# Band masks of dilated attention tiles moved from mask matmuls to ScalarE writes, and attention outputs turned by DMA transposes

**Trace summary.** One profiled execution on the slowest core, in us unless ns is written; L12 is line 12 of the kernel. 1 busy time (PEld: TensorE's weight loads), 2 busy tenths in 40 slices (PEclk: granted clock), 3 DMA queues, 4 the chain that ended last, 5 costly groups with the idle time before them and its releaser, 6 DMA issues.

```text
span 2120.7 us, 38237 instructions; the slowest of 8 cores (2113.2 to 2120.7 us)
## 1 busy us (share of the span) xinstructions
PE 2024.4 (95%) x12692; PEld 1026.1 (48%) x12692; DVE 1046.7 (49%) x1728; ACT 827.2 (39%) x1488; POOL 763.5 (36%) x684
## 2 busy tenths in 40 slices
PE   5899999999999999999988999999999999999997
PEld 2456665444444444444445666644444444444443
DVE  5735585334445443334586546743443534443347
ACT  4477855424223111111436786552242311111124
POOL 3514463423422333333245435434242333333321
PEclk9899999999999999999999999999999999999999
DMA  8111115634431222222232111274443122222214
GB/s 222 31 32 17 18 20 157 131 63 82 78 75 38 40 41 40 40 40 40 95 98 37 26 18 31 69 183 85 75 75 64 36 40 41 41 40 41 40 23 157
DMA packets 21740, 133.62 MB, mean 63 GB/s; under 512 B 2480, under 2 KB 4656, under 8 KB 14320
## 3 DMA queue, kind: packets, MB, share of 16 engines
q0 software_dynamic: 12816, 85.99, 23.0%
q1 hardware_dynamic: 8736, 45.19, 6.2%
HBM read 200.37 MB, written 16.78 MB: 102 GB/s over the span
## 4 chain that ended last, share of the span: by engine, by line
PE 83%; DVE 8%; issue 5%; ACT 2%; DMA 1%; POOL 1%; DVEq 0%; SPq 0%; POOLq 0%; ACTq 0%
PE ps L1144 21%; PE ps L1153 20%; PE ps L1115 15%; PE ps L1135 5%; PE ps L1126 4%; PE ps L987 4%; PE ps L1055 4%; PE ps L1012 3%; PE ps L1093 2%; PE ps L962 1%; DVE tmpA L1259 1%; PE ps L998 1%; DVE hT L1242 1%; DVE xT_sb L1270 1%; DMA xT_sb<-xT 1%
## 5 line engine op out<-in xcount | busy, mean ns | idle before, releaser
L1347 DVE TENSOR_TENSOR xT_sb<-ps,xT_sb 128x512 f32<-128x512 f32 (+1 forms) x584 | 398.0, 683 | 538.4 <-PE ps L1153 411.8
L1414 POOL TENSOR_TENSOR oT<-oT 128x512 bf16<-128x512 bf16 x256 | 273.8, 1070 | 629.6 <-ACT oT L1229 629.5
L1153 PE MATMUL ps<-oT,wr 128*128 128x512 bf16 (+1 forms) x2080 | 467.1, 378 | 10.3 <-DVE xT_sb L1347 6.3
L1144 PE MATMUL ps<-hT,wr 128*128 128x512 bf16 x2048 | 454.4, 379 | 1.3 <-DVE hT L1242 1.3
L1229 ACT ACTIVATE oT<-ps 128x512 bf16<-128x512 f32 x256 | 152.8, 597 | 646.7 <-PE ps L1144 643.5
L1210 ACT ACTIVATE xT_sb<-ps 128x512 bf16<-128x512 f32 (+1 forms) x624 | 326.7, 547 | 184.5 <-PE ps L1047 47.2
L1115 PE MATMUL ps<-hT,wr 128*128 128x512 bf16 x1536 | 363.1, 379 | 0.5 <-ACT xT_sb L1189 0.4
L1153 PEld LDWEIGHTS ps<-oT,wr 128*128 128x128 bf16 x2080 | 203.3, 98 | 254.5 <-issue 22.6
L1144 PEld LDWEIGHTS ps<-hT,wr 128*128 128x128 bf16 x2048 | 200.4, 98 | 243.1 <-issue 2.2
L1115 PEld LDWEIGHTS ps<-hT,wr 128*128 128x128 bf16 x1536 | 149.7, 98 | 180.4 <-issue 2.9
L987 PE MATMUL ps<-hT,wr 128*128 128x512 bf16 x768 | 219.0, 392 | 12.8 <-DVE tmpA L1259 5.1
(11 more groups left out here) (110 smaller groups left out, 1986.5 us busy)
## 6 DMA issues: line engine op xcount, KB each, us to landing
wr<-wstream POOLq DMA_DIRECT2D x42, 1024.0 KB, 8.4
wr<-wstream POOLq DMA_DIRECT2D x32, 960.0 KB, 8.0
wr<-wstream POOLq DMA_DIRECT2D x11, 768.0 KB, 7.1
xT_sb<-xT SPq DMA_DIRECT2D x16, 512.0 KB, 19.7
xT_sb<-xT SPq DMA_DIRECT2D x4, 2048.0 KB, 13.4
xspill<-xT_sb SPq DMA_DIRECT2D x4, 2048.0 KB, 7.0
xT_sb<-xspill SPq DMA_DIRECT2D x4, 2048.0 KB, 12.4
outT<-xT_sb SPq DMA_DIRECT2D x12, 512.0 KB, 2.8
```

What stands on the lines that cost most here:

```text
L1144: m = e.matmul(banks[s["bank"]][:, :], lhsT=wU[:, kc, s["j"] * 128:(s["j"] + 1) * 128], rhs=hT[:, kc, s["tt"] * 512:(s["tt"] + 1) * 512], ...
L1153: m = e.matmul(banks[s["bank"]][:, 0:s["n"]], lhsT=wD[:, jj, s["co"] * 128:(s["co"] + 1) * 128], rhs=uT[s["ui"]][:, jj, s["off"]:s["off"] ...
L1347: e.tensor_tensor(out=dst, in0=banks[s["bank"]][:, 0:n], in1=dst, op=ALU.add).then_inc(sem["x"], C.up("x", i))
L1414: e.tensor_tensor(out=uT[s["ui"]][:, s["j"], :], in0=r, in1=r, op=ALU.mult).then_inc(sem["u"], C.up("u", i))
```

**Timings so far.**

| | before |
|---|---|
| time, median of 3 runs | 2123.39 us |
| time of the profiled execution | 2122.23 us |
| span in the profile, slowest core | 2120.7 us (cores 2113.2 to 2120.7 us) |
| TensorE (PE) busy | 2024.4 us, 95% |
| VectorE (DVE) busy | 1046.7 us, 49% |
| ScalarE (ACT) busy | 827.2 us, 39% |
| GpSimd (POOL) busy | 763.5 us, 36% |
| share of PE in the chain that ended last | 83% |

**Reference program.**

```python
for l in range(2):
    h = rms_norm(x, g_mix)
    z = h @ w_in                          # q, k, v of A and B, q of M, three gate blocks
    # A: dilated sliding windows, 3 groups of 2 heads, (window, dilation) = (128,1), (512,4), (2048,16)
    #    within a residue class: query block i sees key blocks i-1 and i, under this band
    i, j = arange(128)[:, None], arange(256)[None, :]
    s = where((j >= i) & (j <= i + 128) & ~first_block, q @ k.T, -inf)
    o_a = softmax(s) @ v                  # the groups are mixed by their softmax denominators
    # B: 6 heads, causal, own block of 256 and the 3 best past blocks by q . mean(k)
    # M: 4 heads over rms_norm(mem) @ w_mkv, without a mask
    y = sum(sigmoid(gate_i) * (o_i @ P_i) for i in (A, B, M))
    x = x + y @ w_out
    x = x + square(relu(rms_norm(x) @ w_up)) @ w_down
return rms_norm(x, norm_final)
```

**Patch.** The mask matmul of the dilated tiles is dropped. A new step, `premask`, has ScalarE copy the mask into the tile's PSUM bank two tiles ahead of its score matmuls, which then all accumulate onto it. In the A phases the S banks are therefore taken two tiles early, for M tiles as well. The turn matmuls and their ScalarE copies are dropped too: the sync engine's queue issues one DMA transpose of a 128x512 output buffer to oT for each. `mixp` waits for the last transpose of each of the four output buffers.

```diff
     def turn(f):
-        b, bfree = bank["S"].take()
-        s = add("turn", bank=b, bfree=bfree, **f)
-        left["ob"][f["ob"]] = (("turn", s["id"]),)
-        bank_left[b] = (("ocp", s["id"]),)
+        s = add("turn", **f)
+        left["ob"][f["ob"]] = turned[f["ob"]] = (("turned%d" % f["ob"], s["id"]),)
...
+        masked = deque()
+        def to_come(t):
+            b, bfree = bank["S"].take()
+            masked.append((b, bfree))
+            if t["br"] == "A":
+                s = add("premask", t=t, bank=b, bfree=bfree)
+                masked[-1] = (b, (("premask", s["id"]),))
+        early = tiles[0]["br"] == "A"
+        if early:
+            to_come(tiles[0])
+            to_come(tiles[1])
         for i in range(len(tiles) + LOOK):
...
+            if early and i + 2 < len(tiles):
+                to_come(tiles[i + 2])
             if i < len(tiles):
                 t = tiles[i]
-                b, bfree = bank["S"].take()
+                b, bfree = masked.popleft() if early else bank["S"].take()
...
-        fin = ("ocp", last["turn"][1])
+        fin = sum(turned.values(), ())
...  (TensorE)
                         for j, sub in enumerate(t["subs"]):
-                            e.matmul(..., start=j == 0, stop=False, skip_group_check=True)
-                        m = e.matmul(bk[:, 0:n], lhsT=ident, rhs=caus4 if d == 16 else pair[:, 0:n], start=False, stop=True, skip_group_check=True)
+                            m = e.matmul(..., start=False, stop=j == len(t["subs"]) - 1, skip_group_check=True)
...
-                elif k == "turn":
-                    w.wait_ge("fin", s["fin"])
-                    w.all_of(s["bfree"])
-                    for j in range(4):
-                        m = e.matmul(banks[s["bank"]][:, j * 128:(j + 1) * 128], lhsT=obuf[s["ob"]][:, j, :], rhs=ident, start=True, stop=True)
-                    m.then_inc(sem["turn"], C.up("turn", i))
...  (ScalarE)
+                elif k == "premask":
+                    n, bk = s["t"]["n"], banks[s["bank"]]
+                    w.all_of(s["bfree"])
+                    if s["t"]["d"] == 16:
+                        o, a = bk[:, :].rearrange("p (a t) -> p a t", a=4), caus4
+                    else:
+                        o, a = bk[:, 0:n], pair[:, 0:n]
+                    e.activation(out=o, in_=a, func=AF.Copy).then_inc(sem["premask"], C.up("premask", i))
...
-                elif k == "turn":
-                    w.wait_ge("turn", i)
-                    e.activation(out=oT[:, s["chunk"], s["tok0"]:s["tok0"] + 512], in_=banks[s["bank"]][:, :], func=AF.Copy).then_inc(sem["ocp"], C.up("ocp", i))
...  (sync engine)
+                elif k == "turn":
+                    name = "turned%d" % s["ob"]
+                    w.wait_ge("fin", s["fin"])
+                    e.dma_start_transpose(out=oT[:, s["chunk"], s["tok0"]:s["tok0"] + 512].rearrange("p (j t) -> p j t", j=4),
+                                          in_=obuf[s["ob"]][:].rearrange("p j d -> p (j d)")).then_inc(sem[name], C.up(name, i, 16))
```

More of the change, by code:

```diff
@@ L150 @@
     matmul = activation = tensor_tensor = tensor_scalar = scalar_tensor_tensor = wait_ge
-    tensor_copy = memset = dma_start = tensor_reduce = max = then_inc = reciprocal = stream_shuffle = wait_ge
+    tensor_copy = memset = dma_start = tensor_reduce = max = then_inc = reciprocal = stream_shuffle = dma_start_transpose = wait_ge
 class Waits:
@@ L490, in plan @@
     turns = deque()
-    obs = {}
+    obs, turned = {}, {}
     tick = [0]
@@ L726, in plan @@
                     pr = add("mixp", l=l, half=half, c=c, t2=t2, i=i, wi=wi, bank=b, bfree=bfree, rn=rn, ti=ti, sg=s["id"],
-                             fin=fin if i > 0 else afin[half * 2 + t2])
+                             fin=fin if i > 0 else (afin[half * 2 + t2],))
                     bank_left[b] = (("prod", pr["id"]),)
@@ L860, in plan @@
     return steps
-PE_SEMS = ("stat", "mk", "mv", "qk", "v", "score", "pv", "route", "bt", "qm", "gate", "mixp", "wo", "up", "down", "turn")
-ACT_SEMS = ("warm", "sqr", "ln", "rstd", "mk0", "mvt", "vt", "exp", "aln", "aexp", "qa", "qmc", "sig", "relu", "ocp")
+PE_SEMS = ("stat", "mk", "mv", "qk", "v", "score", "pv", "route", "bt", "qm", "gate", "mixp", "wo", "up", "down")
+ACT_SEMS = ("warm", "premask", "sqr", "ln", "rstd", "mk0", "mvt", "vt", "exp", "aln", "aexp", "qa", "qmc", "sig", "relu")
 DVE_SEMS = ( "h", "mk1", "shuf", "cosm", "qk1", "acc", "fin", "afin", "kmr", "kmb", "gsb", "top", "pick", "prod", "x", "outmul", "frec")
 POOL_SEMS = ("eps", "ropefill", "own0", "own", "ones0", "kmb0", "kmz", "vmones", "bt0", "vones", "sinm", "qk0", "y1", "y", "u")
-DMA_SEMS = ("w0v", "cb", "gcol", "memload", "rope", "stored", "aug_set0", "aug_set1", "augz1", "augz2")
+DMA_SEMS = ("w0v", "cb", "gcol", "memload", "rope", "stored", "aug_set0", "aug_set1", "augz1", "augz2", "turned0", "turned1", "turned2", "turned3")
 def build_nc():
@@ L1044, in pe_program @@
                         for j, sub in enumerate(t["subs"]):
-                            e.matmul(bk[:, sub["col"]:sub["col"] + sub["nq"]], lhsT=key[:, sub["st"]:sub["st"] + 127 * d + 1:d],
-                                     rhs=q[:, sub["qp"]:sub["qp"] + sub["nq"]], start=j == 0, stop=False, skip_group_check=True)
-                        m = e.matmul(bk[:, 0:n], lhsT=ident, rhs=caus4 if d == 16 else pair[:, 0:n], start=False, stop=True, skip_group_check=True)
+                            m = e.matmul(bk[:, sub["col"]:sub["col"] + sub["nq"]], lhsT=key[:, sub["st"]:sub["st"] + 127 * d + 1:d],
+                                     rhs=q[:, sub["qp"]:sub["qp"] + sub["nq"]], start=False, stop=j == len(t["subs"]) - 1, skip_group_check=True)
                     elif t["br"] == "B":
@@ L1122, in pe_program @@
                     k0, nk = ((0, 1), (1, 3), (4, 2))[s["i"]]
-                    w.wait_ge(*s["fin"])
+                    w.all_of(s["fin"])
                     w.all_of(s["bfree"])
```

**Outcome.** The edit hardly moved the run time (-0.34%).

The change makes the kernel 0.34% faster: 2116.09 us median (2112.77 to 2119.77, 7 runs) against 2122.53 us (2121.86 to 2124.9, 7 runs), a ratio of 0.9966 with a 95% interval of 0.9956 to 0.9976, about 7 us. The forecast was 19 us.

The account below looks back on a forecast made before the run. TensorE was taken to bound the kernel nearly everywhere, in the attention phases too. From 2123.4 us, less 25 us of dropped matmuls, plus 6 us for VectorE waits and A phase starts, came about 2104 us, range 2091 to 2123 us.

Parts of the forecast that it names:

- The dropped matmuls: On TensorE: 80 mask matmuls (16.4 us) and 160 turn matmuls (8.8 us) go, together 25 us.
- What VectorE gives back: In the A phases: VectorE is the next limit, so PE waits for it more often, 5 us over both layers.
- the room for the copies: On ScalarE: about half busy, it takes on 80 mask copies, loses 40 output copies; two tiles of lead cover latency.
- about 1 us lost at the starts of the A phases: First masks stand behind the last exponentials of the phase before on ScalarE, perhaps about 1 us over six starts.
- The transposes: 40 DMA transposes, 5 MB in all, each with several tiles of time before its buffer is wanted, expected off the path.
- the strongest way to a slower kernel: Transposes hold sync queue or DMA engines tens of microseconds, buffers come late: about 2150 us; slower by over 0.2%: 0.13.

**Why the prediction had the direction right and the size wrong.**

- **The dropped matmuls.** The prediction put 80 mask matmuls at 16.4 us and 160 turn matmuls at 8.8 us, 25 us in all. PE's busy time fell by 25.7 us. This term holds.
- **What VectorE gives back: the step that failed.** The prediction put the new waits for VectorE in the A phases at 5 us over both layers. The A phases, from the first dilated score to the first projection matmul, gave only 4.5 us of the 20.4 us of matmuls dropped in them (101.7 to 99.7 us and 101.8 to 99.3 us), so 15.9 us came back, 8.8 us of it as new waits for VectorE in the list of PE's waits. VectorE, full where the matmuls were dropped, is the main cause of the measured outcome. The argument had taken VectorE's share from two stretches of 20 us, with 15.0 and 17.3 us busy, as if 13% to 25% of it were free. In stretches of 10 us it was 9.57, 9.60, 9.60 and 9.77 us busy before the change: while the rotary products of the next phase are made, VectorE sets the pace, so PE waits for it in most of the time that the dropped matmuls had taken. The test: 9.5 us per layer taken from VectorE there (a part of the rotary adds left out) brought the changed kernel from 2116.1 to 2098.2 us, nearly one for one over two layers, but the kernel before only to 2114.4 us. The distance between the two grew from 6.4 to 16.2 us; of these 9.8 us more, the A phases show 7.5.
- **Why VectorE is full.** Part of its busy time is waiting for GpSimd. A rotary add of 64x512 in plain form took 0.69 us on VectorE where GpSimd did not hold it up, and 1.25 us where a GpSimd instruction had 0.70 us still to run (more in the last section); in strided form the shortest took 1.05 us. The 16 adds in the A phases of layer 0, 8 of either form, took 19.1 us before the change; at 0.69 and 1.05 us it would be 13.9 us. By this estimate some 5 of VectorE's 72 busy us there are such waits. No run moved GpSimd's work away, so what that would give PE is not measured.
- **Order on VectorE.** PE waited for single instructions, such as the add of a finished tile that frees its bank, which VectorE began only behind rotary products issued ahead of them. The Trainium skill, in "PSUM — Partial Sum Buffer", section "Engine vs sequencer instructions", says that the VectorE queue is strictly first in, first out. The trace agrees: a matmul that started at 318.24 us had waited 0.95 us for such an add, and VectorE had run a rotary add from 315.62 us for 1.22 us and then, from 316.88 us for 1.10 us, the add that PE needed.
- **ScalarE.** The prediction gave it the room for the copies, with about 1 us lost at the starts of the A phases. PE waited 1.7 us per layer for mask copies, 3.4 us in both. With the copies cut to 64 columns, which took 25.8 us of work from ScalarE, the A phases shortened by 0.7 to 0.8 us per layer. The room was there; the waits for the copies cost some 2 us more than said.
- **The transposes.** They were expected off the path, and the strongest way to a slower kernel was that they would hold the queue for tens of microseconds. Each landed in 2.4 us at the median (8.0 us the longest), and the kernel with the transposes alone, with the mask matmuls kept, took 2118.5 us against 2123.4 us. The Trainium skill, in "Advanced Engine Details and Errata", section "X-Bar Transpose (TRN2)", says that such transposes are as fast as regular DMAs. The trace agrees for this size: a transpose of 128 KB landed in 2.4 us, a plain load of 192 KB on the same queue in 2.9 us.
- **A term that was missing.** The turns had each taken a bank of the score ring, 20 per layer. Without them the first score tile of layer 1 gets a bank that is still being read, and waits 8.05 in place of 4.67 us. Moving the ring on by two places, to where it stood before, took 3.4 us off that start and 2.0 us off the stretches together, too little to show in the kernel's time. The prediction did not look at what else moves when a step stops taking from a ring.

Together, by the stretches: 25 us of matmuls, less 15.9 us in the A phases and about 1.4 us in the B phases of layer 1. That leaves 8 us, which the median core spans show (2117.7 to 2109.2 us on one die), and the ratio of the times says 7. Of the 15.9 us, 8.8 us are waits for VectorE and 3.4 us waits for mask copies by the list of waits (twice the values of layer 0). The other 3 to 4 us were not tracked down. With VectorE's adds cut in both kernels 7.5 of the 15.9 us came back; VectorE was still 9.3 to 9.6 of 10 us busy in three stretches of the changed kernel then, so this is no upper bound on what it holds.

**What to carry to other kernels.**

Before a matmul is priced at its full length, read the busy shares of the other engines at a grain near the length of a work phase, 5 to 10 us here. VectorE was 72 of 102 us busy in an A stretch, but that was four blocks of 10 us at 96% and a rest at half load. Where another engine is full, what the bounding engine drops turns into a wait; the cheap proof is to take the same work off the full engine in both kernels and to see whether the distance between them grows. Look also at the spread of one instruction's durations: where the same add took 0.69 us in one place and 1.25 us in another, the busy time held a wait for another engine. When a step leaves a ring of buffers, work out which buffer the next users get, above all at the seams between phases.

**What the runs showed of the hardware that had not been expected.**

A VectorE add of two f32 tiles of 64 partitions in SBUF to bf16 took 1.03 to 1.25 us on average at 512 columns, and still 0.51 us at 32 columns and 0.64 us at 128 columns in a strided form. So a cut to a sixteenth of the columns saved little more than half. The groups of the changed kernel with the cut, core 0:

```profile
L1283 DVE TENSOR_TENSOR xT_sb<-tmpA,tmpB 64x512 bf16<-64x512 f32 x32 | 39.7, 1250 | 0.9
...
L1283 DVE TENSOR_TENSOR xT_sb<-tmpA,tmpB 64x32 bf16<-64x32 f32 x16 | 8.2, 511 | 0.5
L1283 DVE TENSOR_TENSOR set<-tmpA,tmpB 64x128 bf16<-64x128 f32 x8 | 5.1, 637 | 0.3
```

These means are not the price of a small add. Single instructions of 64x32 took from 0.19 to 1.13 us, and how long depended on GpSimd, which was working on two f32 tiles in SBUF at the same time. Two pairs from the timeline of the same core, GpSimd's instruction first:

```profile
262.14 1.15 POOL L1403 TENSOR_TENSOR tmpB<-tmpB,rope_sb 128x512 f32<-128x512 f32 x1
262.42 0.92 DVE L1283 TENSOR_TENSOR set<-tmpA,tmpB 64x32 bf16<-64x32 f32 x1
...
267.43 1.15 POOL L1403 TENSOR_TENSOR tmpB<-tmpB,rope_sb 128x512 f32<-128x512 f32 x1
268.66 0.19 DVE L1283 TENSOR_TENSOR set<-tmpA,tmpB 64x32 bf16<-64x32 f32 x1
```

The first add began while GpSimd's instruction was under way and ended 0.05 us after it. The second began after GpSimd's had ended and took 0.19 us. The 64x512 adds of the changed kernel without the cut fit the same picture: 0.69 us at the shortest, and 1.25 us where 0.70 us of a GpSimd instruction was still to run (plain form, core 5, A phases of layer 0). So in this kernel a VectorE add with both inputs in SBUF stood still until GpSimd's instruction had ended, and the profile counts that time as busy time of VectorE.
